# A one-core hybrid decoder layer: work at the first half's end in the order of PE's results, a weights load issued ahead of a reload, and values projected in whole PSUM banks

**Trace summary.** How to read it: one execution, slowest core, us unless ns; L and a number is a source line. 1 busy time by engine, 2 the same in 40 slices (tenths; PEclk the granted TensorE clock), 3 DMA queues, 4 the chain that set the end, 5 groups by cost and what they waited for, 6 DMA issues and landing times.

```text
span 1416.7 us, 21715 instructions
## 1 busy us (share of the span) xinstructions
PE 1371.1 (97%) x9364; PEld 1275.4 (90%) x9364; DVE 631.8 (45%) x959; ACT 381.1 (27%) x545; POOL 62.1 (4%) x105
## 2 busy tenths in 40 slices
PE   7999999977999998999999999999999999999997
PEld 6999998867889887999999989898989898989896
DVE  4324575554225776463434242525252525252427
ACT  5225465512226556261020101010111111111114
POOL 0010322000000320000000000000000000000000
PEclk9999999988999999999999999999999999999999
DMA  5612111333222113121010101110101010101003
GB/s 181 179 64 90 61 61 37 129 119 93 103 75 90 63 59 130 61 75 60 31 60 30 59 30 59 30 59 30 59 30 59 30 59 30 59 30 59 30 1 127
DMA packets 28476, 95.19 MB, mean 67 GB/s; under 512 B 2273, under 2 KB 15873, under 8 KB 19585
## 3 DMA queue, kind: packets, MB, share of 16 engines
q1 hardware_dynamic: 28416, 94.33, 19.2%
HBM read 86.07 MB, written 8.00 MB: 66 GB/s over the span
## 4 chain that ended last, share of the span: by engine, by line
PE 92%; DVE 3%; ACT 2%; DMA 2%; issue 1%; SPq 0%; DVEq 0%; ACTq 0%
PE ps L1699 28%; PE ps L1700 27%; PE ps L1701 27%; PE ps L1706 1%; PE ps L1707 1%; PE ps L1894 1%; PE ps L2009 1%; PE ps L2005 1%; PE ps L1992 1%; PE ps L1737 1%; PE ps L1982 1%; DMA raw<-in_wstream_a 1%; DMA raw<-in_wstream_b 1%; PE ps L1970 1%; DVE wlo L1142 0%
## 5 line engine op out<-in xcount | busy, mean ns | idle before, releaser
L1699 PE MATMUL ps<-f_hi,whi 128*128 128x384 f32 (+1 forms) x1056 | 347.9, 329 | 0.7 <-DVE f_lo L1176 0.7
L1700 PE MATMUL ps<-f_lo,whi 128*128 128x384 f32 (+1 forms) x1056 | 347.7, 329 | 0.0
L1701 PE MATMUL ps<-f_hi,wlo 128*128 128x384 f32 (+1 forms) x1056 | 347.6, 329 | 0.0
L1621 DVE TENSOR_TENSOR gated<-gated,ps 128x384 f32<-128x384 f32 (+1 forms) x66 | 35.1, 532 | 400.1 <-ACT gated L1062 400.1
L1062 ACT ACTIVATE gated<-ps 128x384 f32<-128x384 f32 (+1 forms) x66 | 31.3, 475 | 664.5 <-PE ps L1701 664.5
L1699 PEld LDWEIGHTS ps<-f_hi,whi 128*128 128x128 f32 x1056 | 198.4, 188 | 1.4 <-DVE f_lo L1176 1.0
L1700 PEld LDWEIGHTS ps<-f_lo,whi 128*128 128x128 f32 x1056 | 198.4, 188 | 0.5
L1701 PEld LDWEIGHTS ps<-f_hi,wlo 128*128 128x128 f32 x1056 | 198.4, 188 | 0.0
L1652 DVE TENSOR_TENSOR x_res<-ps,x_res 128x512 f32<-128x512 f32 x198 | 132.6, 688 | 63.8 <-PE ps L1701 63.8
L1699 PE MATMUL ps<-h_hi,whi 128*128 128x320 f32 (+2 forms) x464 | 155.7, 335 | 1.4 <-DVE val L1393 0.9
L1701 PE MATMUL ps<-h_hi,wlo 128*128 128x320 f32 (+2 forms) x464 | 153.3, 330 | 0.0
(11 more groups left out here) (274 smaller groups left out, 1967.9 us busy)
## 6 DMA issues: line engine op xcount, KB each, us to landing
raw<-in_wstream_f SPq DMA_DIRECT2D x33, 1024.0 KB, 4.8
raw<-in_wstream_a SPq DMA_DIRECT2D x19, 1024.0 KB, 4.9
raw<-in_wstream_b SPq DMA_DIRECT2D x16, 1024.0 KB, 4.8
x_res<-in_x_prompt SPq DMA_DIRECT2D x12, 512.0 KB, 4.9
out_y_prompt<-x_res SPq DMA_DIRECT2D x7, 512.0 KB, 2.6
x_res<-in_state_hgrn SPq DMA_DIRECT2D x4, 512.0 KB, 8.8
val<-in_x_prompt SPq DMA_DIRECT2D x4, 512.0 KB, 7.7
out_new_hgrn_s<-x_res SPq DMA_DIRECT2D x4, 512.0 KB, 4.0
```

The costliest lines, as they stand in the source:

```text
L1621: nc.vector.tensor_tensor(gated[:, s, 0:w], gated[:, s, 0:w], ps[:, 2 * s + 1, 0:w], ALU.mult).then_inc(gm_done, 1)
L1699: nc.tensor.matmul(out, a_hi, b_hi, start=first, stop=False)
L1700: nc.tensor.matmul(out, a_hi, b_lo, start=False, stop=False)
L1701: return nc.tensor.matmul(out, a_lo, b_hi, start=False, stop=last)
```

**Starting point.**

- runs: 1420.5, 1419.09, 1420.16 us; median 1420.16
- profiled execution: 1418.43 us, span of its instructions 1416.7 us
- PE busy: 1371.1 us, 97% of the span
- DVE, ACT, POOL busy: 631.8, 381.1, 62.1 us
- mean granted clock of PE: 0.989
- chain that ended last: PE 92%, DVE 3%, ACT 2%, DMA 2%

**Reference program.**

```python
h = rmsnorm(x, norm_mix)
qa, ka, va, ga, lra, qb, fb, ib, gb = split(h @ w_in)   # 4 GLA heads (a), 4 HGRN2 heads (b)
log_alpha = log_sigmoid(lra @ w_a2 + b_a) / 16          # gate of the a heads
o, state = chunk_gated_linear(q, k, v, log_decay, s0)   # recurrence, in chunks
o = head_rmsnorm(o) * silu(gate)                        # "norm" and "gate" below
x = x + concat(oa, ob) @ w_o
x = x + (silu(rmsnorm(x) @ w1) * (rmsnorm(x) @ w3)) @ w2
y = rmsnorm(x)
```

**Change tried.** Three kinds of edit, cut to their core:

```diff
                     store_sample_states([0, 1])
+                    load_o(u0, 3)
                     sp.wait_ge(out_st, 16 * 2)
                     reload_x([0, 1])
-                    load_o(u0, 3)
...
+            def first_out_hi(h):
+                act.wait_ge(og0_dve, h + 1)
+                nc.scalar.activation(pr_main[:, 0, GT:GT + NH_0, :], p_main[:, 0, 0:NH_0, :],
+                                     ACT.Copy).then_inc(oh0_act, 1)
...
+                    if c == NSC - 1:
+                        first_out_hi(h)
                     gate_tiles(h, c, 2)
+                    if c == NSC - 1:
+                        out_hi(C0)
...
+                    split_hi(u0 + O0_UNIT + 2)
+                    act.wait_ge(s_ss, 1)
+                    for g in range(2):
+                        rstd(0, g, ..., True)
+                    turned_hi(1, 0)
+                    split_hi(u0 + O0_UNIT + 3)
+                    for k in range(1, 5):
+                        turned_hi(1, k)
+                    split_hi(u0 + O0_UNIT + 4)
...
                     gate_tiles(h, c, 1)
+                    if c == NSC - 1:
+                        first_gate_o(h)
                     mask(C)
+                    if c == NSC - 1:
+                        first_out_lo(h)
...
                         gate_o(C0)
+                        out_lo(C0)
                         gate_o(C0 + 1)
-                        out_lo(C0)
...
                     add_tiles(2, range(4)).then_inc(ev_v, 1)
+                    for k in range(3, 5):
+                        turned_lo(1, k)
                     split_lo(o0 + 4)
-                    for k in turns_in(0, 3):
+                    for k in range(5, KT_D):
                         turned_lo(1, k)
...
+V_BANKS = [[(4, 5, 6, 7, 2), (0, 1, 3, 2, 7)], [(0, 1, 2, 6), (4, 5, 0, 1)]]
+                        for k in range(KT_D // 2):
+                            kk = part * KT_D // 2 + k
+                            last = three(ps[0:rows, V_BANKS[h][pair][t], :],
+                                         h_hi[:, kk, a], h_lo[:, kk, a], w_hi[:, k], w_lo[:, k],
+                                         kk == 0, kk == KT_D - 1)
...
                 else:
+                    o_tile(1, 0)
+                    o_tile(1, 1)
+                    o_tile(0, 4)
                     o_tile(0, 2)
-                    for t in (0, 1, 2):
-                        o_tile(1, t)
+                    o_tile(1, 2)
                     pe.wait_ge(st_done, 2 * NSC)
-                    o_tile(0, 4)
                     o_tile(1, 4)
```

More of the change, by code:

```diff
@@ L22 @@
 NH = HA + HB
+NH_0 = NH - 2
 V = 128
@@ L921, in values @@
                     u = u0 + V0_UNIT + v
+                    if v % 2 == 0:
+                        return
                     act.wait_ge(used, u + 1)
+                    cols = slice(256 * (v - 1), 256 * (v + 1))
                     for t in range(2):
-                        last = nc.scalar.activation(val[:, t, 256 * v:256 * (v + 1)],
-                                                    ps[:, 4 * (u % 2), 256 * t:256 * (t + 1)], ACT.Copy)
-                    last.then_inc(ev_a, 1)
+                        last = nc.scalar.activation(val[:, t, cols], ps[:, V_BANKS[h][v // 2][t], :], ACT.Copy)
+                    last.then_inc(ev_a, 2)
                 split_after(0)
@@ L1389, in values @@
                         split_lo(u + 1)
+                    if v % 2 == 0:
+                        return
                     dve.wait_ge(used, u + 1)
+                    cols = slice(256 * (v - 1), 256 * (v + 1))
                     for t in range(2, 5 if bc else 4):
                         rows = P if t < 4 else NS
[L1393 to L1396, removed]
+                        last = nc.vector.tensor_copy(val[0:rows, t, cols], ps[0:rows, V_BANKS[h][v // 2][t], :])
+                    last.then_inc(ev_v, 2)
                 values(0)
@@ L1829, in token_major @@
                     pe.wait_ge(lo_done, u + 1)
[L1830 to L1833, removed]
-                    for t, (_, rows, col) in enumerate(half_tiles(h)):
-                        for k in range(KT_D):
+                    if r < V0_UNIT + 2:
+                        pe.wait_ge(ev_v, u0 + V0_UNIT + 1)
+                        pe.wait_ge(ev_a, 2 + act_copies_before(u0 + V0_UNIT - 1))
+                    w_hi = whi[s][:].rearrange("p (k n) -> p k n", k=KT_D // 2)
+                    w_lo = wlo[s][:].rearrange("p (k n) -> p k n", k=KT_D // 2)
+                    pair, part = divmod(r - V0_UNIT, 2)
+                    for t, (_, rows, col) in enumerate(half_tiles(h)):
+                        if pair == 1 and part == 0:
+                            if h == 0 and t == 1:
+                                pe.wait_ge(z_dve, 1)
+                            if h == 0 and t == 2:
+                                pe.wait_ge(z_s_dve, 1)
+                            if t == 3 - h:
+                                pe.wait_ge(ev_a, 2 + act_copies_before(u))
+                                pe.wait_ge(ev_v, u + 2)
+                        for k in range(KT_D // 2):
+                            kk = part * KT_D // 2 + k
                             a = slice(col, col + rows)
-                            last = three(ps[0:rows, 4 * (u % 2) + t // 2, 256 * (t % 2):256 * (t % 2 + 1)],
-                                         h_hi[:, k, a], h_lo[:, k, a], w_hi[:, k], w_lo[:, k],
-                                         k == 0, k == KT_D - 1)
+                            last = three(ps[0:rows, V_BANKS[h][pair][t], :],
+                                         h_hi[:, kk, a], h_lo[:, kk, a], w_hi[:, k], w_lo[:, k],
+                                         kk == 0, kk == KT_D - 1)
                     last.then_inc(used, 1)
@@ L1922, in o_tile @@
                         pe.wait_ge(ln_act, 4 * NSC)
-                    if r == 0:
+                    if r == 0 and t == 0:
+                        pe.wait_ge(ol0_dve, h + 1)
+                    elif r == 0:
                         pe.wait_ge(ol_dve, split_count(C0 + t) if t < 4 else NSC + 1)
@@ L1929, in o_tile @@
                     for k in range(NH):
+                        if r == 0 and t == 0 and k == NH_0:
+                            pe.wait_ge(ol_dve, split_count(C0))
                         if t < 4:
@@ L2250, in _layout, with values_unit @@
     qa, ka, va, ga, lra, qb, fb, ib, gb = (int(s) for s in starts)
+    def values_unit(m):
+        c = v_cols[2 * (m // 2)]
+        return unit(w_in[D // 2 * (m % 2):D // 2 * (m % 2 + 1)], D // 2, c, 512)
     def unit(w, rows, first, cols):
@@ L2264, in _layout @@
     w_o = f["w_o"][0].reshape(NH, V, D)[ORDER].reshape(NH * V, D)
-    wstream_b = np.stack([unit(w_in, D, c, 256) for c in v_cols] + [unit(w_o, D, 256 * j, 256) for j in range(4)])
+    wstream_b = np.stack([values_unit(m) for m in range(V_UNITS)] + [unit(w_o, D, 256 * j, 256) for j in range(4)])
     w1, w3, w2 = f["w1"][0], f["w3"][0], f["w2"][0]
```

64 lines of the change are left out of this document (40 added, 24 removed).

**After the run.** Run time went down by 1.6%.

| | before | changed |
|---|---|---|
| median, us (lowest to highest) | 1420.33 (1419.09 to 1420.91), 4 runs | 1397.31 (1394.7 to 1398.58), 4 runs |
| ratio, 95% interval | | 0.9837, 0.982 to 0.9854 |
| profiled execution: time, span, mean clock | 1418.43, 1416.7, 0.989 | 1396.33, 1394.5, 0.993 |

The changed kernel is 23.0 us faster. In the profiled executions the span is 22.2 us shorter; predicted were 24.7.

What follows compares the result with a forecast made beforehand. PE bounds the kernel: its matmuls, standstills and lost clock. Gains 5.9 + 0.6 + 13.6 + 0.9 + 3.7 = 24.7 us take the profiled 1418.43 to 1393.7; the median lies 1.7 higher: 1395.5 us, range 1390 to 1402.

Steps and rivals of the forecast that it cites:

- the sample stretch: Sample state updates and output tiles before the second half's A units: these start 14.2 us earlier, 13.6 counted as gain.
- the wait for update 3: PE's 9.9 us wait for a sample state update goes, as rstd no longer stands behind the weights load.
- update 5 and the stores behind it keep their chain: From the end of update 5 to the awaited turned tile no link changes: 16.3 us, from 311.2 to 327.5.
- PE waits at turn 7: In the sample stretch PE waits for a turned tile at turn 7 instead of turn 5: 5.8 us instead of 8.9.
- The new wait for x: At `o_tile(2, 2)` PE waits about 1.3 us, since the stores must land before the reload of x.
- The rival of the load in the way: Sample stretch: the earlier weights load stretches stores or reload by 2.8 us: 1398.3; both, 1401. Chance 0.13.
- The values: Both halves: 864 matmuls of 256 columns become 432 of 512, gaining 5.9 us, with 2.9 as the bound.
- Whole banks give little: Rival on the values: the 512-column step is that of the A units, so 1398.5 us. Chance 0.12.
- the two ends: Output tiles at each half's end: PE's waits shrink or go, gaining 0.6 us in the first half, 3.7 in the second.
- The clock: After the 5.8 us wait in the sample stretch PE again runs at half clock: 2.6 us of full-speed work lost.

Runs made afterwards that it cites:

- the bank changed every three: The changed kernel with every second value unit going depth outside, tiles inside, so the written bank changes every three matmuls: 1396.51 us, ratio 0.9846.
- both orders: The changed kernel with the second half's first A unit load between the stores and output unit 3's load behind the reload of x: 1386.86 us, ratio 0.9773.
- the 32 bytes: The kernel with both orders of loads changed, plus 32 empty bytes a partition ahead of the raw weights and behind the split ones: 1381.99 us, ratio 0.9735.
- the 36 KB: The kernel with both orders of loads changed, x placed behind the split weights so these lie 36 KB a partition lower: 1386.92 us, ratio 0.977.

**Why the prediction was right, and where not.**

**The mechanism of the sample stretch was right**, place by place: the wait for update 3 goes, the reload is late next, update 5 and the stores behind it keep their chain, and PE waits at turn 7. The new wait for x was put at 1.3 us and is 2.1; that for the turned tile at 5.8 and is 6.0; the stretch at 13.6 us and is 13.3.

**The rival of the load in the way was half right.** The store took 5.15 us where it had taken 4.64 and takes 4.92 with the load behind; the reload took 6.2 where it had 5.4, and 4.5 with the load behind. Over all traces, the six with the load ahead have 5.1 to 5.2 us for the store and 6.0 to 6.3 for the reload, the eight with it behind 4.6 to 5.0 and 4.4 to 5.5. So the load stretches the store by 0.2 to 0.5 us and the reload by 0.8 to 1.7 in these kernels, not by the 2.8 that the rival priced. By the rule of the Trainium skill that the prediction weighed (DMA: Bandwidth & Descriptors, section "Queues, rings and completion order": descriptors in ring order) the stores are not held up and the reload is. For the reload the trace agrees; for the stores, at 0.2 to 0.5 us, it can hardly say.

**What the prediction did not see** is that of the two edits in this stretch one is idle: with the load behind again the changed kernel has 80.4 us, with it ahead 80.5. It had ordered them into one chain and priced only the sum.

**The values are the mis-sized term.** Predicted were 5.9 us, with 2.9 as the bound by the A units' row; the second is what the rival *Whole banks give little* said. Measured are 60.25 - 58.91 = 1.3 us in the first half and 2.4 - 0.9 = 1.5 in the second, 2.9 in all. The step is 0.2333, the A units' 0.2342 and not the feed-forward's 0.2271. The reason given for choosing the feed-forward's row (the moving operand is the weights) was the failing step: units with the moving operand from the weights went at 0.2333 or 0.2269, by what the other operand was. Of 24.7 - 22.2 = 2.5 us too much, this term is 3.0; the two ends, at 0.5 us more than predicted each, gave part of it back, which is luck.

**The ends.** First half: 1.1 us gained for 0.6, with the predicted wait (0.99 for 1.1). Second half: 4.2 us for 3.7, both waits gone, and the tile order was needed for it, as the working had it (7.7 us of other tiles ahead of chunk 2).

**The clock** was counted as lost once more, 2.6 us. After the 6.0 us wait it did fall: `o_tile(3, 3)` took 4.64 us where 2.8 is full speed, and turn 7 ahead of it 1.1 where 0.5 is, 2.4 us lost. After the 2.1 us wait it did not. One reading of the rows was wrong: the clock is not below full in two slices alone. A digit 9 there is 90% or more, and it hides a third stretch, 275.5 to 282.3 us before and 273.7 to 280.6 in the changed kernel, with the mean of 0.83 in 270 to 290 us in both. PE had no wait there; it had just done matmuls of 64 and 32 columns. It costs both kernels the same, 3.4 us, and so does not touch the sum.

**What to carry to other kernels.**

When a wait ends at an instruction that stands in an engine's order behind the split of a late load, change the order first: here it gave 11.6 us, and the earlier load, 5.4 us by itself, gave nothing on top. After a wait is removed, follow the next transfer in the chain to what its issue stands behind; one A unit's load moved ahead of the last stores gave 8 us more, the wait and the half clock behind it together. Price a new matmul shape by both of its operands, and if two rows of the trace differ by a few ns, take the range until it is measured.

**What the runs showed of the hardware that was not expected.**

**A matmul's step depends on where its operands start.** A move by 32 bytes (and of what lies behind by 64) took 4.9 us from a kernel of 1387, and one by 36 KB nothing.

**The clock does not follow the length of one wait.** The granted clock in 300 to 308 us, with a wait for x of 2.1 us in the changed kernel, 2.2 with the bank changed every three, 1.2 with both orders, and 1.2 with the 32 bytes:

```profile
300.00:308.00 8.00, 5.86 (x87) 1.00 0.45 136
```

```profile
300.00:308.00 8.00, 5.90 (x60) 0.79 0.34 104
```

```profile
300.00:308.00 8.00, 7.99 (x89) 1.00 0.65 188
```

```profile
300.00:308.00 8.00, 6.81 (x92) 0.79 0.75 233
```

It fell to the lower level for part of the stretch in the second and fourth and not in the first and third, so waits of the same length had both outcomes. Waits of 4.9 us and more in this stretch came with a fall in every kernel that had them. This also blurs small differences: the profiled execution of the fastest kernel has 0.74 in 270 to 290 us where the one without the 32 bytes has 0.91, some 3.4 us (20 x 0.17), and 1.7 us more in 300 to 308, and its span is only 1.3 us shorter while its median is 4.9 lower. Against the kernel with the 36 KB, which has 0.74 there as well, its span is 4.5 us shorter.
